# A hybrid decoder layer: the w_out stage holds its split weights, loads into the next stage's buffers, sums squares on VectorE and takes roots by Ln and Exp

**Trace summary.** One profiled execution on the slowest core, in us unless ns is written; L12 is line 12 of the kernel. 1 busy time (PEld: TensorE's weight loads), 2 busy tenths in 40 slices (PEclk: granted clock), 3 DMA queues, 4 the chain that ended last, 5 costly groups with the idle time before them and its releaser, 6 DMA issues. The chain is left out here.

```text
span 3066.5 us, 46307 instructions
## 1 busy us (share of the span) xinstructions
PE 2860.5 (93%) x16294; PEld 2736.0 (89%) x16294; DVE 1666.7 (54%) x2541; ACT 1225.2 (40%) x2135; POOL 512.6 (17%) x661
## 2 busy tenths in 40 slices
PE   4899998999999977989977999999999998999997
PEld 3899997888888867989866999999999998999997
DVE  6300002666666654225667788778877764544453
ACT  4211112444444423225535445545554543443432
POOL 5555300111111101212220000000011110010100
PEclk9999999999999978999997999999999998999999
DMA  3477522332333345545464444444434425544442
GB/s 127 176 258 255 189 75 80 94 90 89 88 90 92 95 136 188 168 151 183 138 218 160 156 171 172 163 166 171 166 127 170 171 99 193 171 152 133 134 152 79
DMA packets 228267, 451.28 MB, mean 147 GB/s; under 512 B 23296, under 2 KB 179520, under 8 KB 214336
## 3 DMA queue, kind: packets, MB, share of 16 engines
q1 hardware_dynamic: 221840, 403.99, 39.0%
q0 software_dynamic: 6336, 46.14, 4.1%
HBM read 330.80 MB, written 120.41 MB: 147 GB/s over the span
## 5 line engine op out<-in xcount | busy, mean ns | idle before, releaser
L495 PE MATMUL bank<-x_hi_ffn,pair_hi_ffn 128*128 128x346 f32 (+1 forms) x1848 | 596.0, 322 | 11.2 <-DVE x_lo_ffn L482 7.3
L496 PE MATMUL bank<-x_hi_ffn,pair_lo_ffn 128*128 128x346 f32 (+1 forms) x1848 | 595.7, 322 | 0.0
L497 PE MATMUL bank<-x_lo_ffn,pair_hi_ffn 128*128 128x346 f32 (+1 forms) x1848 | 595.1, 322 | 0.0
L137 PE MATMUL bank<-h_hi_sb,w_hi_sb 128*128 128x416 f32 x1400 | 512.8, 366 | 15.9 <-POOL h_lo_sb L253 15.2
L139 PE MATMUL bank<-h_lo_sb,w_hi_sb 128*128 128x416 f32 x1400 | 495.1, 354 | 0.0
L138 PE MATMUL bank<-h_hi_sb,w_lo_sb 128*128 128x416 f32 x1400 | 493.4, 352 | 0.0
L424 ACT ACTIVATE pair_hi_ffn<-pair_raw 128x512 fp32r<-128x512 f32 x448 | 280.7, 628 | 272.9 <-PE bank L497 269.8
L495 PEld LDWEIGHTS bank<-x_hi_ffn,pair_hi_ffn 128*128 128x128 f32 x1848 | 350.5, 190 | 13.7 <-DVE x_lo_ffn L482 8.6
L496 PEld LDWEIGHTS bank<-x_hi_ffn,pair_lo_ffn 128*128 128x128 f32 x1848 | 349.5, 189 | 0.0
L428 DVE TENSOR_TENSOR pair_lo_ffn<-pair_raw,pair_hi_ffn 128x512 fp32r<-128x512 f32 x448 | 307.0, 688 | 78.0 <-ACT pair_hi_ffn L424 64.4
L497 PEld LDWEIGHTS bank<-x_lo_ffn,pair_hi_ffn 128*128 128x128 f32 x1848 | 349.3, 189 | 0.0
(11 more groups left out here) (289 smaller groups left out, 4417.0 us busy)
## 6 DMA issues: line engine op xcount, KB each, us to landing
pair_raw<-w_ffn_sums SPq DMA_DIRECT2D x64, 1024.0 KB, 6.6
pair_raw<-w_ffn_in SPq DMA_DIRECT2D x64, 768.0 KB, 4.4
z<-z_stage_sb SPq DMA_DIRECT2D x175, 208.0 KB, 1.9
w_raw_out<-w_ffn_out SPq DMA_DIRECT2D x60, 512.0 KB, 3.5
src_raw_out<-act SPq DMA_DIRECT2D x55, 416.0 KB, 4.2
x_pre_sb<-w_ffn_in POOLq DMA_DIRECT2D x22, 1024.0 KB, 5.5
w_ffn_sums<-x_pre_sb POOLq DMA_DIRECT2D x22, 1024.0 KB, 4.6
w_raw_sb<-w_in SPq DMA_DIRECT2D x35, 512.0 KB, 4.2
```

Source lines behind the costliest of these rows:

```text
L137: pe.matmul(out, w_hi, x_hi, start=first, stop=False)
L495: pe.matmul(out, w_hi, x_hi, start=k == 0 and q < 4, stop=False, skip_group_check=True)
L496: pe.matmul(out, w_lo, x_hi, start=False, stop=False, skip_group_check=True)
L497: last = pe.matmul(out, w_hi, x_lo, start=False, stop=k == 3, skip_group_check=True)
```

**Timings so far.**

| | us |
|---|---|
| median of 3 runs (lowest to highest) | 3070.52 (3069.92 to 3071.05) |
| the profiled execution's own time, and its span | 3068.38, 3066.5 |
| TensorE matmuls busy | 2860.5 (93%) |
| VectorE busy, ScalarE busy, GpSimd busy | 1666.7, 1225.2, 512.6 |
| w_out stage: first matmul starts, last of block 4 starts | 1371.86, 1602.36 |
| feed-forward stage: first matmul starts | 1632.49 |
| drain of the w_out stage: one column sum on TensorE; one Sqrt on ScalarE | 0.97, 0.61 |
| w_out stage, 1462 to 1507: VectorE busy, ScalarE busy | 26.60, 24.28 |

**Reference program.**

```python
m = (sigmoid(gate_a) * (A @ w_branch_a) + sigmoid(gate_b) * (B @ w_branch_b)) @ w_out   # "merged" @ w_out
x = x + RMSNorm_post_mix(m)
f = (gelu(causal_dwconv3(u)) * g) @ w_ffn_out,   [u, g] = RMSNorm_pre_ffn(x) @ w_ffn_in
x = x + RMSNorm_post_ffn(f)
# RMSNorm(v, w) = v * rsqrt(mean(v * v) + 1e-6) * w
```

**Change tried.** The w_out stage gets a function of its own, mix_out_phase. All 8 units of w_out are loaded and split once and stay in SBUF as high and low parts. The raw weights are loaded into the memory of x_raw, the raw source blocks into that of the two pair_raw buffers, all of which the feed-forward stage uses next; the loads of that stage's first x then wait for the split weights and are issued in block 3, those of its weights in block 4, and VectorE scales x in block 3 and subtracts in block 4. The squares of y and of x are added by VectorE in wide adds and summed by one product with ones each; GpSimd has no work in the stage. Root and reciprocal become Ln, then Exp with scale -0.5, on ScalarE, in both output stages. The five blocks are written out without a hardware loop. The retired signals only free semaphores.

```diff
@@ -1709,7 +1713,292 @@
         body(n - 1, True)
...
+    xT = dram["xT"].rearrange("(k p) t -> k p t", p=P)
...
+        w_hi, w_lo = sb("w_hi", [P, U, 8, P], F32R), sb("w_lo", [P, U, 8, P], F32R)
+        s_hi, s_lo = sb("src_hi", [P, KD, TB], F32R), sb("src_lo", [P, KD, TB], F32R)
+        y, x, sq = sb("y", [P, NT, TB]), sb("x", [P, NT, TB]), sb("sq", [P, NT, TB])
+        acc, rstd = sb("acc", [P, TB]), sb("rstd", [P, TB])
+        norm_w, ones, eps = sb("norm_w", [P, NT]), sb("ones", [P, P]), sb("eps", [P, 1])
+        w_stage = pairs.x_raw[:].rearrange("p q k c -> p (q k c)")[:, 0:U * 8 * P].rearrange("p (u a c) -> p u a c", u=U, a=8)
+        src_stage = [w[:].rearrange("p q k c -> p (q k c)")[:, 0:KD * TB].rearrange("p (k t) -> p k t", k=KD) for w in pairs.w_raw]
+        w_in = [S[f"w_out_in{i}"] for i in range(4)]
+        src_in = [S[f"merged_in{i}"] for i in range(KK)]
+
...
+        def _(sp):
+            def load_src(b, kk):
+                if b > 0:
+                    sp.wait_ge(S["src_hi_ready"].sem, S["src_hi_ready"].count((b - 1) * KK + kk + 1))
+                if b > 1:
+                    sp.wait_ge(S["src_lo_ready"].sem, S["src_lo_ready"].count((b - 2) * KK + kk + 1))
+                sp.dma_start(src_stage[b % 2][:, two(kk)], dram["merged"][two(kk), :, tokens(b)].rearrange("t p c -> p t c")
+                             ).then_inc(src_in[kk].sem, 16)
+
+            def load_w(un):
+                if un >= 4:
+                    sp.wait_ge(S["w_out_hi_ready"].sem, S["w_out_hi_ready"].count(un - 3))
+                sp.dma_start(w_stage[:, un], dram["w_out"][un]).then_inc(w_in[un % 4].sem, 16)
+
+            def load_residual(b):
+                if b > 0:
+                    sp.wait_ge(S["y_stored"].sem, S["y_stored"].count(b * 32))
+                    sp.wait_ge(S["x_squared"].sem, S["x_squared"].count(2 * b))
+                sp.dma_start(x[:], xT[:, :, tokens(b)].rearrange("k p t -> p k t")).then_inc(S["residual_in"].sem, 16)
+
+            def store(b):
+                for half in range(2):
+                    sp.wait_ge(S["y_added"].sem, S["y_added"].count(b * 2 + half + 1))
+                    sp.dma_start(dram["x1"][four(half), :, tokens(b)].rearrange("k p t -> p k t"), x[:, four(half)]
+                                 ).then_inc(S["y_stored"].sem, 16)
+
+            for kk in range(KK):
+                load_w(kk)
+                load_src(0, kk)
+            sp.dma_start(norm_w[:], dram["norm_mix_post"]).then_inc(S["const_in"].sem, 16)
+            pairs.load_norm(sp)
+            for un in range(KK, U):
+                load_w(un)
+            for b in range(NB):
+                if b > 0:
+                    store(b - 1)
+                load_residual(b)
+                if b == 3:
+                    sp.wait_ge(S["w_out_lo_ready"].sem, S["w_out_lo_ready"].count(U))
+                    pairs.load_x(sp, 0)
+                if b == NB - 1:
+                    sp.wait_ge(S["src_lo_ready"].sem, S["src_lo_ready"].count(NB * KK))
+                    for i in range(2):
+                        pairs.load(sp, Turn(pairs, 0, i))
+                else:
+                    for kk in range(KK):
+                        load_src(b + 1, kk)
+            store(NB - 1)
+            sp.wait_ge(S["y_stored"].sem, S["y_stored"].count(NB * 32))
+
+        @block.scalar
+        def _(act):
+            def copy(out, in_):
+                return nc.scalar.activation(out, in_, ACT.Copy)
+
+            def split_w(un):
+                act.wait_ge(w_in[un % 4].sem, w_in[un % 4].count(16 * (un // 4 + 1)))
+                copy(w_hi[:, un], w_stage[:, un]).then_inc(S["w_out_hi_ready"].sem, 1)
+
+            def split_src(b, kk):
+                act.wait_ge(src_in[kk].sem, src_in[kk].count(16 * (b + 1)))
+                if b > 0:
+                    act.wait_ge(S["unit_done"].sem, S["unit_done"].count((b - 1) * U + KK + kk + 1))
+                copy(s_hi[:, two(kk)], src_stage[b % 2][:, two(kk)]).then_inc(S["src_hi_ready"].sem, 1)
+
+            def evacuate(b, half):
+                if b > 0:
+                    act.wait_ge(S["y_added"].sem, S["y_added"].count((b - 1) * 2 + half + 1))
+                    act.wait_ge(S["tree"].sem, S["tree"].count((b - 1) * TREE + (7, 10)[half]))
+                for j in range(4):
+                    if j < 3:
+                        act.wait_ge(S["column_full"].sem, S["column_full"].count(b * 6 + 3 * half + j + 1))
+                    else:
+                        act.wait_ge(S["unit_done"].sem, S["unit_done"].count(b * U + KK * (half + 1)))
+                    bank = pg.bank[BANKS[half][j]][:, :TB]
+                    copy(y[:, 4 * half + j], bank)
+                    last = nc.scalar.activation(sq[:, 4 * half + j], bank, ACT.Square)
+                    last.then_inc(S["column_read"].sem, 1)
+
+            def root(out, sums, n, scale, ready):
+                act.wait_ge(S[sums].sem, S[sums].count(n + 1))
+                nc.scalar.activation(out, SUMS[:, :TB], ACT.Ln, bias=eps[:], scale=scale).then_inc(S["log_taken"].sem, 1)
+                act.wait_ge(S["log_taken"].sem, S["log_taken"].count(2 * n + (1 if sums == "y_summed" else 2)))
+                nc.scalar.activation(out, out, ACT.Exp, scale=-0.5).then_inc(ready.sem, 1)
+
+            def root_y(b):
+                if b > 0:
+                    act.wait_ge(S["y_added"].sem, S["y_added"].count(2 * b))
+                root(rstd[:], "y_summed", b, 1.0 / D, S["y_rstd_ready"])
+
+            def square_x(b):
+                for half in range(2):
+                    act.wait_ge(S["y_added"].sem, S["y_added"].count(b * 2 + half + 1))
+                    act.wait_ge(S["tree"].sem, S["tree"].count(b * TREE + 5))
+                    nc.scalar.activation(sq[:, four(half)], x[:, four(half)], ACT.Square).then_inc(S["x_squared"].sem, 1)
+
+            def root_x(b):
+                root(pairs.rstd[:, tokens(b)], "x_summed", b, 1.0 / D, pairs.rstd_ready)
+
+            nc.scalar.preload_act_table_set("natural_log_exp_and_others")
+            act.wait_ge(S["const_set"].sem, S["const_set"].count(2))
+            for kk in range(KK):
+                split_w(kk)
+                split_src(0, kk)
+            for un in range(KK, U):
...
+            for b in range(NB):
+                if b > 0:
+                    root_y(b - 1)
+                    square_x(b - 1)
+                evacuate(b, 0)
+                for kk in range(KK):
+                    if b > 0 and kk == 2:
+                        root_x(b - 1)
+                    if kk == 3:
+                        evacuate(b, 1)
+                    if b + 1 < NB:
+                        split_src(b + 1, kk)
+            root_y(NB - 1)
+            square_x(NB - 1)
+            root_x(NB - 1)
+
...
+            def add(b, step, out, a, c):
+
+                dve.wait_ge(tree.sem, tree.count(b * TREE + step))
+                v.tensor_tensor(out, a, c, ALU.add).then_inc(tree.sem, 1)
+
+            def add_y(b, half):
+                dve.wait_ge(S["column_read"].sem, S["column_read"].count(b * NT + 4 * half + 4))
+                at = 4 * half
+                v.tensor_tensor(sq[:, at:at + 2], sq[:, at:at + 2], sq[:, at + 2:at + 4], ALU.add).then_inc(tree.sem, 1)
+                add(b, 2 * half + 1, sq[:, at], sq[:, at], sq[:, at + 1])
+                if half:
+                    if b > 0:
+                        dve.wait_ge(S["x_summed"].sem, S["x_summed"].count(b))
+                    add(b, 4, acc[:], sq[:, 0], sq[:, 4])
+
+            def norm(b, half):
+                dve.wait_ge(S["y_rstd_ready"].sem, S["y_rstd_ready"].count(b + 1))
+                for n in range(4 * half, 4 * half + 4):
+                    last = v.scalar_tensor_tensor(y[:, n], y[:, n], norm_w[:, n:n + 1], rstd[:], ALU.mult, ALU.mult)
+                last.then_inc(S["y_normed"].sem, 1)
+                dve.wait_ge(S["residual_in"].sem, S["residual_in"].count((b + 1) * 16))
+                dve.wait_ge(S["y_normed"].sem, S["y_normed"].count(b * 2 + half + 1))
+                v.tensor_tensor(x[:, four(half)], x[:, four(half)], y[:, four(half)], ALU.add).then_inc(S["y_added"].sem, 1)
+
+            def add_x(b):
+                dve.wait_ge(S["x_squared"].sem, S["x_squared"].count(2 * b + 1))
+                v.tensor_tensor(sq[:, 0:2], sq[:, 0:2], sq[:, 2:4], ALU.add).then_inc(tree.sem, 1)
+                dve.wait_ge(S["y_summed"].sem, S["y_summed"].count(b + 1))
+                add(b, 6, acc[:], sq[:, 0], sq[:, 1])
+                dve.wait_ge(S["x_squared"].sem, S["x_squared"].count(2 * b + 2))
+                v.tensor_tensor(sq[:, 4:6], sq[:, 4:6], sq[:, 6:8], ALU.add).then_inc(tree.sem, 1)
+                add(b, 8, sq[:, 4], sq[:, 4], sq[:, 5])
+                add(b, 9, acc[:], acc[:], sq[:, 4])
+
+            v.memset(ones[:], 1.0).then_inc(S["const_set"].sem, 1)
+            v.memset(eps[:], EPS).then_inc(S["const_set"].sem, 1)
```

(173 more changed lines are left out.)

21 lines of the change are left out of this document (1 added, 20 removed).

**Outcome.** Change in run time: -1.4%.

| | before | after |
|---|---|---|
| median, us (lowest to highest) | 3070.22 (3068.57 to 3071.05) | 3027.22 (3025.88 to 3029.21) |
| profiled execution, its span | 3068.38, 3066.5 | 3029.21, 3027.4 |
| w_out stage, from the first matmul's start to the last's | 230.50 | 195.63 |
| its drain: last matmul to the next stage's first | 30.13 | 26.06 |
| last matmul on the weights to the end of the kernel | 19.9 | 17.7 |

Faster, by a ratio of 0.9861 (95% interval 0.9849 to 0.9873), 43.0 us. Of the spans' 39.1 us, 34.9 lie between the stage's first and last matmul, 4.1 in its drain, 2.2 in the drain of the w_ffn_out stage, and 1.6 in the gap ahead of the first matmul (13.7 to 12.1 us). The feed-forward stage took 891.2 and 891.3 us.

What follows compares the result with a forecast made beforehand. TensorE was taken to bound the w_out stage. 38 us (blocks) + 4.5 (stage drain) + 2.1 (last drain) - 4 (held-up block 4) made 41 us less, 3029 us, range 3018 to 3043.

Steps and rivals of the forecast that it cites:

- 38 for the blocks: w_out stage, blocks 1 to 4: 39 us each, 156 against 194.3 us, so 38 us less.
- 4 for a held-up block 4: w_out stage: VectorE's in-order scaling of the next x in block 3 may delay block 4's source splits; 4 us charged.
- two column sums of about 1 us each: w_out blocks: sums that remain in each block after sixteen narrow matmuls and a copy fall away.
- The 194.3 us taken for the old blocks 1 to 4: w_out stage before the change: the length against which 156 us was set, giving 38 us less.
- the terms given for it: w_out drain: reciprocals to Exp, 4.3 us less; parts matmuls (3.0) against adds (2.2); y tree 0.8 more; 4.5 less together.
- Last drain of the kernel: Drain of the w_ffn_out stage: its reciprocal goes too, 2.1 us less.
- a row of 14.7 us: w_out stage: TensorE's waits for the re-split weights, 14.7 us in all, named as part of its excess time.
- waits for banks: w_out stage: named without a size as part of TensorE's excess, beside weight waits and column-sum matmuls.
- the reload queued behind the next stage's loads: w_out block 4: a weight reload queued behind the next stage's loads; said to go when w_out is split once.

**Why the time was foretold well and its main cause was not.**

The forecast was 3029 us, 41 us less; measured were 3027.22 us, 43.0 us less, inside its range of 3018 to 3043. Its terms, by the traces:

- Body of the w_out stage (its first to its last matmul): forecast 34 us less, as 38 for the blocks minus 4 for a held-up block 4; measured 34.9 less (230.5 to 195.6). Three errors met there, and that they nearly cancelled is luck. The steady blocks were put at 39 us and take 37.7: two column sums of about 1 us each were charged, but they add 0.73 us each: in the new kernel 120 matmuls and one sum take 23.38 us, 72 and one sum 14.32 us, which makes 0.189 us a matmul. The 194.3 us taken for the old blocks 1 to 4 began 1.8 us before block 1 did; from its first matmul on they took 192.1 us. And the charge of 4 us for block 4 was too small: with the next x's load issued ahead of the store instead of behind it, the body falls by a further 6.6 us and the kernel to 3021.33 us.
- Drain of the stage: forecast 4.5 less, though the terms given for it add up to 4.3; measured 4.1. Last drain of the kernel: forecast 2.1, measured about 2.2. Most of both is the 2.75 us reciprocal giving way to an Exp of 0.55 us, twice in the first and once in the second.
- Not forecast: the gap before the stage's first matmul shrank by 1.6 us.
- Of the splits 32 of 40 leave the loop, as forecast, but only 20 of 28 loads: the raw weights of three of the eight units had stayed in SBUF before.

The step that failed is the cause of the lost time in the steady blocks 1 to 3. The forecast laid the stage's lost time first to weights that are split anew in every block, by a row of 14.7 us in which TensorE waits for the low part of the weights, and mentioned waits for banks only in passing; of GpSimd it said nothing. The main cause in the steady blocks was that GpSimd added the squares of y, one by one out of two buffers. In the old kernel its first add of a block took 4.5 us, up to 8.2, against 1.08 us for the same add in the w_ffn_out stage; ScalarE stood 24.4 us for it over the stage, and then both emptied the banks late and split the weights late. With those adds alone moved to VectorE, over eight buffers, and every weight still loaded and split as before, the old kernel took 3056.83 us, 12.8 of the 43.0 us, and the body 215.0 us, 15.5 of the 34.9 us, in the mean 4.1 us in a steady block. It is the largest single part of the gain that was measured by itself.

Of the 14.7 us of waits for weights only 3.1 us lay in blocks 1 to 3, and these went with GpSimd's adds. The other 11.6 us lay in the last block, and with the adds moved 11.3 us were still there. Keeping the split weights did remove these, as the forecast had it, but half of them were the price of something else that VectorE did first. The forecast named the reload queued behind the next stage's loads; it came 16.0 us late, and TensorE waited 1.5 us for it. With the 3.67 MB of weight loads moved behind it, the body fell by only 3.7 us (3066.83 us). What held TensorE longest there, 5.8 us in the old kernel and 5.4 with those loads moved, was VectorE standing in order at the scaling of the next x until its load had landed. The change moved that wait into block 3 and kept about 4.2 us of TensorE's waits; the rest of the 6.6 us that an earlier load takes away is in large part the lower clock behind them (granted 0.50 from 1529.5 to 1532.5).

The slow add is the sharing of VectorE's and GpSimd's way to SBUF as far as the traces can tell; no run shows it by itself. The add began as VectorE's two-input adds did and ended 0.94 us after them, in three blocks alike with 4.52 us; and with the squares of y put back on GpSimd in the changed kernel, an add that met only the end of VectorE's work took 1.40 us and ended 0.94 us after it again. The Trainium skill, GPSIMD Engine Reference, section 1 (Specifications), says that the two engines share their SBUF interfaces and that VectorE instructions with two SBUF inputs contend; by that rule the trace agrees, 4.52 against 1.08 us.

What the rest was: with the squares of x also added by VectorE instead of by sixteen narrow matmuls, and the next stage's weight loads moved back, the body is 206.9 us, about 8 less, of which about 1.8 us a block are the matmuls and their copy. The last 11.2 us are the split weights kept in SBUF together with all that comes with it, the missing reloads, the earlier place of the next x and the Ln and Exp without table loads; these were not parted. Nearly all of them are in the last block. The work of splitting is a small share: with blocks 1 to 3 split anew from raw weights in SBUF, into a buffer for each unit, the changed kernel takes 3030.09 us, not clear of scatter, its body 4.2 us longer.

The parts overlap, so the shares depend on the order. With the weights kept and the squares of y put back on GpSimd, the body grew by only 4.1 us (3033.46 us), not 15.5. ScalarE then has no splits to be late with, and in that kernel the add took 1.34 us in the mean, as it seldom met VectorE. How much of the smaller price is due to the one and how much to the other stays open, and so does how much of the 15.5 us was the slow add and how much the two buffers.

**What to carry to other kernels.**

Ask of every wait what made its releaser late, and follow it two or three engines back: rows "waits for the split weights" ended here at an add on GpSimd in the steady blocks (3.1 us), and in the last block (11.6 us) half of it behind a load for the next stage, so split such a row by block before putting a cause to it. Compare one operation's mean with the same operation elsewhere in the kernel; a fourfold duration points to contention, and moving the work to the busier engine can be the cheaper way. Work for the next stage that an in-order engine does early is free only once its load has landed; place the load by when that engine will reach the work.

**What the runs showed of the hardware that was not expected.**

- A GpSimd add of two 128x416 operands took 1.08 us alone, 4.52 us beside two wide two-input adds of VectorE, and 8.19 us beside a longer chain of two-input operations. It ended 0.94 to 0.95 us after the last wide add each time; in the last case VectorE's chain went on, and the scaling behind the wide adds took 1.40 us instead of about 0.5.
- A column sum of two float32 matmuls over 416 tokens adds 0.73 us to a dense stream at the full clock, while in the drains of the new kernel the pair took 1.57 and 1.76 us.
- With TensorE busy without a break the granted clock stayed at 1.00 for 115.6 us. In the old kernel, whose blocks 1 to 3 had waits of 0.4 to 2.1 us, it was 0.93 to 0.96, and after the wait of 5.76 us it was 0.50 from 1561 to 1566 (the lower of the two levels), with a matmul every 0.35 instead of 0.19 us.
